# A decoder block on eight cores: scratch, level order, and the places of convolution, column sums and splits dealt out anew

### Which function is being tuned?

```python
sh1, sc1, gt1, sh2, sc2, gt2 = split(silu(c) @ w_ada + b_ada, 6)
h = rms_norm(x, g_mix) * (1 + sc1) + sh1
cv, cg, q, k, v, og, a_low = split(h @ w_in)
u = causal_depthwise_conv(cv * sigmoid(cg), conv_w, conv_b)      # 31 taps
y_conv = silu(layer_norm(u, ln_g, ln_b))
log_a = log_sigmoid(a_low @ w_a2 + b_a2) / 16
o = gla(q * HEAD_K ** -0.5, k, v, log_a)                         # gated linear attention, causal, 4 heads
y_gla = rms_norm(o, gla_norm_g) * silu(og)
x = x + gt1 * (concat(y_conv, y_gla) @ w_out)
h = rms_norm(x, g_ffn) * (1 + sc2) + sh2
gate, up = split(h @ w_ffn_in, 2)
x = x + gt2 * ((silu(gate) * up) @ w_ffn_out)                    # 2816 wide
out = rms_norm(x, g_final) * (1 + scf) + shf
```

### What was edited?

Six edits, in neutral order:

1. The squares of the earlier rows have one scratch for all tiles, e_squares, over buffers of the own gates; the wait for the four u_rows is gone, and a wait for the last own subtraction (subk6) takes its place.
2. LEVELS begins with 1, so the finest level is the first to be made and picked. The operands of the levels stand beside other blocks (beside), and two memsets a little later.
3. The column sums of sh2 go from v3 to project(0), the step of m_sh2 with them; the second step of sc2 goes from the end of FIRST to tile 1.
4. The convolution goes from tiles 3, 4, 7, 8 to 4, 5, 8, 9, its rows come behind xn3, xn4, xn7, xn8, and the layer norm's steps stand one tile later.
5. The steps on sc2 and gt1 are dealt out anew, and sc2 is summed in tile 7.
6. From attention to FFN, sog is scaled with the gain once and multiplied with the attention output ahead of rstd; one product with rs follows. The splits of ga0 and up0 stand after the first two residuals, those of dn0 and ga1 ahead of h2t, and their high parts inside the second `row_rstd`.

```diff
-LEVELS = [64, 32, 16, 8, 4, 2, 1]
+LEVELS = [1, 64, 32, 16, 8, 4, 2]
...
-BESIDE_TILE = {2: [("sc2", 2)], 3: [("sc2", 3), ("sc2", 4)], 4: [("sc2", 5), ("sc2", 6)], 5: [("sc2", 7)],
-               6: [("gt1", 0)], 7: [("gt1", 1), ("gt1", 2)], 8: [("gt1", 3), ("gt1", 4)], 12: [("gt1", 5)]}
+BESIDE_TILE = {1: [("sc2", 1)], 2: [("sc2", 2)], 3: [("sc2", 3)], 4: [("sc2", 4), ("sc2", 5)], 5: [("sc2", 6), ("sc2", 7)],
+               8: [("gt1", 0), ("gt1", 1)], 9: [("gt1", 2), ("gt1", 3)], 12: [("gt1", 4)], 13: [("gt1", 5)]}
...
-CONV_TILE = {3: 0, 4: 1, 7: 2, 8: 3}
-SUM_TILE = 6
+CONV_TILE = {4: 0, 5: 1, 8: 2, 9: 3}
+SUM_TILE = 7
...
-ROWS_BACK = {"xn3": 0, "xt5": 1, "xn6": 2, "xn7": 3}
+ROWS_BACK = {"xn3": 0, "xn4": 1, "xn7": 2, "xn8": 3}
...
+        e_squares = r_g.restart().put("e_squares", [D])
...
-                    if i == 0:
-                        for j in range(CT):
-                            act.wait_ge(rows_out[j], 16)
-                    elif i == 4:
-                        gl_p.wait(act, f"lev{L[-1]}")
-                    e_sq.done(act.activation(e_sq0[:] if i < 4 else e_sqo[:], raw[:, n % RAW], ACT.Square, accum_out=e_ssq[:, i:i + 1]), "sq")
+                    gl_v.wait(act, f"subk{L[-1]}")
+                    e_sq.done(act.activation(e_squares[:], raw[:, n % RAW], ACT.Square, accum_out=e_ssq[:, i:i + 1]), "sq")
...
-                row_rstd(x1_a, x1_v, n, n)
+                row_rstd(x1_a, x1_v, n, n, [] if n == 0 else ["dn0", "ga1"])
...
-                if i == SUM_TILE:
+                if i == 0:
+                    ada_v.wait(pe, f"sh2{KD - 1}")
+                    gain_v.wait(pe, "cb")
+                    sums = column_sum(bank[7], pacc, sum_p, "sh2", 1)
+                elif i == SUM_TILE:
...
```

More of the change, by code:

```diff
@@ L425, in build_program @@
         s_a = Line(sem("s_a"), [f"t{k}" for k in range(KD)]
-                   + ["s", "sq0", "sq1", "ln0", "rstd0", "ln1", "rstd1", "hi0", "hi1"])
-        s_v = Line(sem("s_v"), [f"mt{k}" for k in range(KD)] + ["s1"]
-                   + [f"{s}{n}" for n in range(NCH) for s in ("g", "sog", "y", "lo")])
+                   + ["s", "sq0", "sq1"] + [f"{s}{n}" for n in range(NCH) for s in ("ln", "rstd", "hi")])
+        s_v = Line(sem("s_v"), [f"mt{k}" for k in range(KD)] + ["sog", "s1", "g0", "g1"]
+                   + [f"{s}{n}" for n in range(NCH) for s in ("y", "lo")])
         QUARTER = [(n, h) for n in range(NCH) for h in range(2)]
@@ L810, in row_rstd @@
                                   f"part{n}")
+                        for name in between:
+                            first_part(name)
                 line.wait(act, f"sq1{n}")
@@ L851, in _ @@
                 first_part(f"wo{n + 6}")
-            for n in range(NCH):
                 s_v.wait(act, f"y{n}")
@@ L1206, in _ @@
             second_part("xn0")
+            for m, k in BESIDE_TILE[1]:
+                vector_step(m, k)
             earlier_keys(1)
@@ L1262, in _ @@
             second_part("wo2")
+            og_a.wait(dve, f"og{CT - 1}")
+            s_v.done(dve.tensor_scalar(sog[:], sog[:], vec("gla_g"), HEAD_K ** -0.5, ALU.mult, ALU.mult), "sog")
             s_p.wait(dve, "kv")
@@ L1271, in _ @@
                 vector_step(m, k)
[L1272 to L1273 removed]
+            s_v.wait(dve, "sog")
             for n in range(NCH):
[L1275 to L1283 removed]
+                s_p.wait(dve, f"o{n}")
+                s_a.wait(dve, f"sq{n}")
+                s_v.done(dve.tensor_tensor(oy[:, n].rearrange("p (h t) -> p h t", h=HEADS),
+                                           bank[0 if n == 0 else 3][:].rearrange("p (h t) -> p h t", h=HEADS), sog[:, :, chunk(n)],
+                                           ALU.mult), f"g{n}")
+                second_part(f"wo{4 + n}")
+            for n in range(NCH):
+                s_a.wait(dve, f"rstd{n}")
+                s_v.wait(dve, f"g{n}")
+                s_v.done(dve.tensor_tensor(oy[:, n], oy[:, n], rs[:, n], ALU.mult), f"y{n}")
+                second_part(f"wo{6 + n}")
                 s_a.wait(dve, f"hi{n}")
@@ L1288, in _ @@
                 row_sum(gt1, "gt1", h, bank[1 + h])
-            second_part("ga0")
-            second_part("up0")
             def residual(line, gains, n, h, step):
@@ L1306, in _ @@
                     residual(x1_v, gt1, n, h, step)
+                if n == 0:
+                    second_part(["ga0", "up0"][h])
             gain_v.wait(dve, "gain2")
@@ L1322, in _ @@
             second_part("dn0")
+            second_part("ga1")
             ffn_input(0)
@@ L1511, in own_diagonal @@
                     gl_p.done(ins, f"diag{n}")
-            def second_shift():
-                ada_v.wait(pe, f"sh2{KD - 1}")
-                gain_v.wait(pe, "cb")
-                return column_sum(bank[7], pacc, sum_p, "sh2", 2)
             def convolve(j):
@@ L1547, in _ @@
                         ins = three(bank[p % 4][:], [(h_hi[:, 2 * i + k, t], h_lo[:, 2 * i + k, t], hi[:, s, half(k)], lo[:, s, half(k)])
-                                                     for k in range(2)], start=i == 0, stop=i == 3, beside=sums)
+                                                     for k in range(2)], start=i == 0, stop=i == 3)
                     free(ins, name)
@@ L1688, in _ @@
                     earlier_gate(i)
-                if i in (9, 11):
-                    conv_norm((9, 11).index(i))
+                if i in (10, 12):
+                    conv_norm((10, 12).index(i))
             gate(2)
```

40 lines of the change are left out of this document (14 added, 26 removed).

### Where does the old version spend its time?

One profiled execution on the slowest core, in us unless ns is written; L12 is line 12 of the kernel. 1 busy time (PEld: TensorE's weight loads), 2 busy tenths in 40 slices (PEclk: granted clock), 3 DMA queues, 4 the chain that ended last, 5 costly groups with the idle time before them and its releaser, 6 DMA issues.

```text
span 526.4 us, 10021 instructions; the slowest of 8 cores (509.2 to 526.4 us)
## 1 busy us (share of the span) xinstructions
PE 458.8 (87%) x3218; PEld 411.9 (78%) x3218; DVE 359.3 (68%) x510; ACT 272.0 (52%) x473; POOL 14.4 (3%) x15
## 2 busy tenths in 40 slices
PE   2619999779879699999999996899999999999991
PEld 1419999668758598788899765898999999999990
DVE  1798869936936635777756486677758776875637
ACT  2206789456535436578684636553534444353514
POOL 0002000000000000000000001100000000000003
PEclk9999999998988869999999999999999999999997
DMA  8999849935968954576644952499668977876202
GB/s 240 317 317 341 274 131 268 225 102 157 252 201 221 249 139 126 200 226 223 200 152 148 375 179 68 143 312 322 251 225 283 319 222 262 289 250 225 92 0 80
DMA packets 33603, 113.28 MB, mean 215 GB/s; under 512 B 3969, under 2 KB 7058, under 8 KB 33298
## 3 DMA queue, kind: packets, MB, share of 16 engines
q1 hardware_dynamic: 32562, 108.98, 65.8%
q10 hardware_dynamic: 992, 3.67, 2.1%
HBM read 111.00 MB, written 1.64 MB: 214 GB/s over the span
## 4 chain that ended last, share of the span: by engine, by line
PE 56%; DVE 13%; DMA 12%; issue 8%; ACT 8%; SPq 1%; DVEq 1%; ACTq 0%; POOL 0%; POOLq 0%
PE bank L1791 20%; PE bank L1405 8%; PE bank L1406 7%; PE bank L1407 7%; DMA ada<-ada 4%; PE bank L1613 4%; DMA ada_sb<-ada 3%; DVE lo L903 3%; DMA raw<-xn 3%; PE bank L1530 2%; DVE pacc L1077 2%; ACT hi L578 1%; DVE acc L920 1%; DMA u_rows<-u 1%; PE bank L1705 1%
## 5 line engine op out<-in xcount | busy, mean ns | idle before, releaser
L903 DVE TENSOR_TENSOR lo<-raw,hi 128x1024 fp32r<-128x1024 f32 x123 | 148.0, 1221 | 61.2 <-ACT hi L578 61.1
L578 ACT ACTIVATE hi<-raw 128x1024 fp32r<-128x1024 f32 x123 | 126.9, 1050 | 61.5 <-PE bank L1407 47.1
L1791 PE MATMUL bank<-h_hi,hi 128*128 128x256 f32 x352 | 98.4, 280 | 4.7 <-POOL h_lo L564 2.2
L1791 PE MATMUL bank<-h_hi,lo 128*128 128x256 f32 x352 | 97.8, 278 | 0.0
L1791 PE MATMUL bank<-h_lo,hi 128*128 128x256 f32 x352 | 97.8, 278 | 0.0
L1791 PEld LDWEIGHTS bank<-h_hi,hi 128*128 128x128 f32 x352 | 66.1, 188 | 6.8 <-issue 5.8
L1791 PEld LDWEIGHTS bank<-h_lo,hi 128*128 128x128 f32 x352 | 66.5, 189 | 0.8
L1791 PEld LDWEIGHTS bank<-h_hi,lo 128*128 128x128 f32 x352 | 66.1, 188 | 0.0
L1077 DVE SCALAR_TENSOR_TENSOR pacc<-ada_sb,cact,pacc 128x1024 f32<-128x1024 f32 x42 | 53.8, 1282 | 9.5 <-DMA ada_sb<-ada 8.2
L1405 PE MATMUL bank<-h_hi,hi 128*128 128x256 f32 (+1 forms) x136 | 40.9, 301 | 0.9 <-DVE lo L903 0.7
L1405 PE MATMUL bank<-wk_hi,hi 128*128 128x272 f32 x112 | 37.6, 335 | 3.5 <-DVE pacc L1077 3.3
(11 more groups left out here) (231 smaller groups left out, 888.2 us busy)
## 6 DMA issues: line engine op xcount, KB each, us to landing
ada_sb<-ada SPq DMA_DIRECT2D x48, 512.0 KB, 5.9
raw<-wfi SPq DMA_DIRECT2D x44, 512.0 KB, 4.8
raw<-wfo SPq DMA_DIRECT2D x22, 512.0 KB, 5.1
raw<-win SPq DMA_DIRECT2D x21, 512.0 KB, 7.8
ada<-ada SPq DMA_DIRECT2D x16, 512.0 KB, 6.4
raw<-xt SPq DMA_DIRECT2D x14, 512.0 KB, 5.9
raw<-xn SPq DMA_DIRECT2D x14, 512.0 KB, 5.3
raw<-wout SPq DMA_DIRECT2D x8, 512.0 KB, 4.7
```

Source lines behind the costliest of these rows:

```text
L578: act.activation(hi[:, n % SPLIT], raw[:, n % RAW], ACT.Copy).then_inc(split_hi, 1)
L903: dve.tensor_tensor(lo[:, n % SPLIT], raw[:, n % RAW], hi[:, n % SPLIT].bitcast(F32), ALU.subtract).then_inc(split_lo, 1)
L1791: ins = pe.matmul(bank[f % 3][:, o:o + OWN], w_part[:, s, c], h_part[:, k], start=o == k == n == 0, stop=k == KD - 1 and n == 2, skip_grou ...
```

### How long did it take before?

| | us |
|---|---|
| median of 3 runs | 524.79 (522.27 to 526.18) |
| the profiled execution | 527.97 |
| its span on core 3, the last | 526.4 |
| spans of the others, core 0 to 7 without 3 | 515.6, 517.0, 516.6, 509.2, 518.7, 519.2, 521.2 |
| busy on core 3: TensorE | 458.8 (87%) |
| VectorE | 359.3 (68%) |
| ScalarE | 272.0 (52%) |

### What happened to the run time?

The kernel now needs 3.3% less time.

The changed kernel takes 0.9667 of the time of the kernel before, 95% interval 0.9627 to 0.9707: of 524.06 us (the median of four runs of the kernel before) that is 506.6. The profiled execution took 505.88; 507 was forecast.

What follows compares the result with a forecast made beforehand. Bound: TensorE waits, half clock and busy DMA ahead of the FFN. Core 3: 526.4 − (6.9 + 5.9 + 10.8 + 4.85 − 2.1) = 500.05; last core 502.5; with overhead 504.1; plus 3 for the clock, 507 us; range 500 to 518.

Steps and rivals of the forecast that it cites:

- The 10.8: Tiles 5 and 6: gain in us from waits at turn(5), project(6) and half clock behind, 1.39 + 3.27 + 6.11.
- First tile: Start to first state update: square no longer waits for u_rows, first update at 129.0 instead of 135.86, 6.9 us won.
- The 1.94: First matmul of v3: its wait of 1.94 us goes once the column sums of sh2 move to project(0).
- Tile 3: Gate of tile 3: xn4 ahead of convolution rows wins 5.9 us (3.82 + 2.1); a wait of 1.1 stays.
- the first rival: Tile 3: DMA engines stay the bound, xn4 still lands 10.4 us after issue, 513.5 us in all; chance 0.2.
- xn4 over 8 us to landing: Tile 3: sign that the forecast is wrong, if the transfer of xn4 takes over 8 us.
- 1.39: Tile 5: turn(5)'s wait of 1.39 us behind a step of sc2, counted as won.
- Attention to FFN: Between attention and FFN: fewer products behind rstd and moved splits, FFN starts 4.85 us sooner.
- 2.46 + 3: Last core: core 1 starts its first v block 2.46 us later than core 3, plus 3 for a clock fall.
- the waits only move (524): Tiles 3, 5 and 6: ada and xn blocks as late in new tiles, 5.9 and 10.8 not won; chance 0.09.
- the third rival: Waits move and xn8, xn9 come 5.9 us late each, landing over 10 after issue: 536 us; chance 0.05.
- The fourth: First tile: square still waits for its new scratch's last reader, 1.94 won instead of 6.9, 512 us; chance 0.04.

Runs made afterwards that it cites:

- e1: Changed kernel with the squares of the first four tiles over u again, waiting for the four u_rows: 536.91 us (kernel before on that chip 546.31).
- e12: Changed kernel with the column sums of sh2 back in v3 instead of project(0): 0.9695 of the kernel before.
- e2: Changed kernel with the rows of the convolution's part 1 ahead of xn4 again: 538.60 us (kernel before on that chip 546.31).
- e4: Changed kernel with the second step of sc2 moved behind the fifth pick of the levels: 0.9635 of the kernel before.
- e9: e4 with the convolution, its rows and the layer norm's steps yet a tile later, sc2 summed in project(8): 0.9894 of the kernel before.
- e11: Changed kernel with convolution and rows placed as before, steps and sums as changed: 0.9885 of the kernel before.
- e5: Changed kernel with the steps on sc2 and gt1 and the sums of sc2 as before: 0.9688 of the kernel before.
- e10: e4 with steps dealt out so that no pair precedes a tile without a convolution: 502.68 us, 0.9622 of the kernel before.
- e3: Changed kernel with the stretch from attention to FFN as before: 535.34 us (kernel before on that chip 546.31).
- c0: The changed kernel itself, unaltered, run again as yardstick: 0.9678 of the kernel before.

### Why was the prediction right in time, and where its reasons were not?

The time and the three stretches came out within 1 us, but of the four terms one has a part under the wrong edit, and the largest was put down to one edit alone where another does the same. Some of the agreement is luck. The 10.8 was read on core 3 of one execution, on which project(6) waited longest (0.2 to 3.3 over the cores): from first to last update core 3 wins 13.7 us, the median of the cores 7.0.

**First tile: right, with one part misplaced.** The wait for u_rows was the main part (e1: 3.5 to 5.6 us at turn(0)). From turn(0) to the first update 18.4 were forecast and 18.45 measured on the cores without a fall of the clock. The 1.94 at v3 I gave to the column sums; e12 shows that 1.26 of it came from the operands of a level ahead of the last step, an edit that stands in no term of the prediction. Both edits were made, so the sum held.

**Tile 3: right in kind.** The order of the transfers sets the wait (e2). The remaining wait was forecast as 1.1; it is 0 to 2.8 over the cores, so the first rival, the DMA engines as the bound, is there in a weak form. In the profile of e4 the time won ahead of this gate is lost again by the end of the tiles, and in e9 part of the wait moves on to the next gate. The sign "xn4 over 8 us to landing" was set too tight: 8.03 on core 3 and 8.79 on core 7, with the forecast otherwise as it was.

**Tiles 5 and 6: the right size on core 3, and more than one cause.** VectorE's last step of sc2 and project(6) and project(7) of the changed kernel, core 3:

```profile
167.25 1.28 DVE L1072 SCALAR_TENSOR_TENSOR pacc<-ada_sb,cact,pacc 128x1024 f32<-128x1024 f32 x1
```

```profile
165.34 0.39 PE L1408 MATMUL bank<-wk_hi,hi 128*128 128x272 f32 x1
...
174.02 0.39 PE L1408 MATMUL bank<-wk_hi,hi 128*128 128x272 f32 x1
```

The step ends at 168.5, 3.2 us behind the start of project(6) and 5.5 ahead of project(7). So the extra tile that the prediction counted on is there and is used, and e11 shows that it suffices without the new places. But e5 shows that the new places suffice without it: there the last step of the old deal ends 2.8 ahead of project(6). Two things are different in tile 6 then: other rows stand on the queue ahead of the ada block, and tile 5 has a convolution (3.66 us) in front of project(6). Which of the two does how much wasn't tried apart. So 3.27 and 6.11 belong to neither edit alone, and in time the deal adds nothing that shows.

Two steps failed. "1.39" was taken as won, but the wait moved from turn(5) to turn(6), where it is 1.05, and another 1.05 stands at turn(10). The reason is in the row above: the second step of tile 5 runs in the time of tile 6, ahead of e_ka, and tile 6 has no convolution to cover it, though the prediction had "tiles 6 and 7 have no step". e10, with one step there, has neither gap.

**Attention to FFN: right.** 5.0 for the 4.85, counted from the end of the last update; 0.5 of it lies ahead of yg, so the table has 4.3 in its last row. e3 brings the 1.28 and the 44.6 us back.

**The clock.** One core in two was forecast to fall behind the new gap; five of eight did in the profile above and five in c0's, three to five in the others with that gap; the last core, at 504.3, is one of them. It ends 4.5 us behind core 3, and 2.46 + 3 was forecast, but from other parts: it is 1.4 later at turn(0), the fall behind turn(1) costs 1.9, not 3, and the rest comes at gate(3), where it waits 2.83 and falls a second time. That second fall is a "half-clock stretch in tiles 4 to 9", one of the signs of being wrong, on this core alone. The Trainium skill, "TensorE: Matmul & The Clock Gate", section "What's actually happening", has the lower clock as the default that activity releases, at times not tied to the kernel. The traces agree: one gap of 2.06 us, 0.57 behind it on core 7 and 1.00 on core 3. At a gap of 0.86 (e4 twice, e10) on none of 24 cores did the first update come late. In the kernel before, tile 6 runs at 0.55 to 0.63 on the five cores where project(6) waited 1.1 to 3.3 us, and at 1.00 on the three where it waited 0.2 to 0.4.

**The other rivals.** That the waits only move (524) and that they move and grow (536) didn't happen in the changed kernel: xn8 and xn9 land 4.4 to 9.2 us after their issue, where over 10 was to decide for the third rival, and the second pair of rows left waits of 1.2 us at most behind it. The fourth fell with the square of xn0, which waits for nothing. e9, one tile further, comes out at 0.9894, by other waits than the third rival's.

### What carries over to other kernels?

When several edits of one stretch are costed, a sum that comes out right proves none of the terms: undo them one at a time, and where two could have the same gain, look at all four combinations: here each of two edits took the same wait away by itself, so that undoing either one alone left it away. In a stretch where the DMA engines are never idle, order the transfers by when their block is needed, and expect part of what is won ahead of it to be waited for there. A short step in front of a chain that TensorE waits for can cost more than its length, as the clock may fall behind the gap: a step of 1.28 us cost 1.2 us on three cores and 3 on five. The same step a few instructions later left a gap of 0.86 and no fall.
